# Latent attention: turning probabilities and queries in 64-row halves, with the groups placed between the two parts of the scores

## What was changed

- Each 128x128 block is turned as two 64-row halves, which go to different PSUM banks (`turn_halves`); a group now holds the blocks of both heads and fills two banks of three. ScalarE copies half 0 of every group out and VectorE half 1, in strips of 64 columns.
- There are fewer and larger groups: "full" and "diag" for a tile, two instead of four for the queries.
- `scores` is cut into `nope_scores` and `rope_scores`. TensorE's order in a step is now: full group of tile n-2, nope scores, (values), diag group of tile n-2, rope scores, queries; the step of tiles 0 and 2 is spread likewise over two tiles' scores. The orders of ScalarE and VectorE follow.
- A group begins when VectorE has emptied the group two before it and ScalarE the one just before it.

```diff
 class LatentGroups:
 
 
-    KEEP = 3
+
     LAG = 2
 
     def __init__(self):
-        self.number, self.on_act, self.order = {}, {}, {}
-        counts = [0, 0]
-        for key, act in self.listed():
+        self.number, self.by_act, self.by_dve = {}, {}, {}
+        for key in self.listed():
             self.number[key] = len(self.number)
-            self.on_act[key] = act
-            counts[act] += 1
-            self.order[key] = counts[act]
+            self.by_dve[key] = len(self.by_dve) + 1
+            self.by_act[key] = sum(k[0] != "inv" for k in self.number)
         self.keys = list(self.number)
 
     @staticmethod
     def of_tile(i):
 
-        r = i % 4
-        if i < 2:
-            return ["diag"]
-        if i < 4:
-            return ["diag0", "diag1"]
-        return ["full0", "full1"] + (["diag"] if r < 2 else ["diag0", "diag1"])
+        return ["diag"] if i < 4 else ["full", "diag"]
 
     def listed(self):
-        for n in range(4 * TILES + 8):
+        for n in range(4 * TILES + 6):
             p, i = divmod(n, TILES)
-            if self.LAG <= n < 4 * TILES + self.LAG:
-                u = n - self.LAG
-                for a, what in enumerate(self.of_tile(u % TILES)):
-                    yield ("turn", u, what), 1 - a % 2
+            u = n - self.LAG
+            turns = 0 <= u < 4 * TILES
+            if turns and u % TILES >= 4:
+                yield ("turn", u, "full")
+            if 1 <= p <= 4 and i == 1:
+                yield ("inv", p - 1, 0)
+            if turns:
+                yield ("turn", u, "diag")
             if p < 3 and i in (2, 4):
-                for part in range(2):
-                    yield ("q", p + 1, (i - 2) + part), 0
-            if 1 <= p <= 4 and i == 1:
-                yield ("inv", p - 1, 0), 0
+                yield ("q", p + 1, i // 2 - 1)
             if 1 <= p <= 4 and i == 5:
-                yield ("inv", p - 1, 1), 0
+                yield ("inv", p - 1, 1)
 
...
-    def t_bank(key):
-        return core.bank[4 + G.number[key] % G.KEEP]
+    def t_bank(key, half):
+        return core.bank[4 + (2 * G.number[key] + half) % 3]
...
         def emptied(eng, key):
-            eng.wait_ge(s["emptied_act" if G.on_act[key] else "emptied_dve"], G.order[key])
+            eng.wait_ge(s["emptied_act"], G.by_act[key])
+            eng.wait_ge(s["emptied_dve"], G.by_dve[key])
 
         def tile_emptied(eng, u):
-            for what in G.of_tile(u % TILES)[-2:]:
-                emptied(eng, ("turn", u, what))
+            emptied(eng, ("turn", u, "diag"))
 
         @block.tensor
         def _(pe):
             def begin(key):
                 n = G.number[key]
-                if n >= G.KEEP:
-                    emptied(pe, G.keys[n - G.KEEP])
-                return t_bank(key)
+                if n >= 2:
+                    pe.wait_ge(s["emptied_dve"], G.by_dve[G.keys[n - 2]])
+                if n >= 1:
+                    before = G.keys[n - 1]
+                    if before[0] == "inv":
+                        pe.wait_ge(s["emptied_dve"], G.by_dve[before])
+                    pe.wait_ge(s["emptied_act"], G.by_act[before])
+
+            def turn_halves(key, at, rows, width):
+                for half in range(2):
+                    part = slice(half * HEAD, (half + 1) * HEAD)
+                    mm = pe.transpose(t_bank(key, half)[0:width, at * HEAD:(at + 1) * HEAD], rows(part), c["ident"][part, part])
+                return mm
 
             def turn_q(p, part):
-                bank = begin(("q", p, part))
-                half = part % 2
-                for a in range(4):
-                    t = 4 * half + a
-                    if part < 2:
-                        mm = pe.transpose(bank[:, a * P:(a + 1) * P], Qn[:, t, 2 * p:2 * p + 2, :].rearrange("p h d -> p (h d)"), c["ident"])
+                key = ("q", p, part)
+                begin(key)
+                for t in range(TILES):
+                    if part == 0:
+                        mm = turn_halves(key, t, lambda rows: Qn[rows, t, 2 * p:2 * p + 2, :].rearrange("p h d -> p (h d)"), P)
                     else:
-                        mm = pe.transpose(bank[0:2 * ROPE, a * P:(a + 1) * P], Qr[:, t, 2 * p:2 * p + 2, :].rearrange("p h d -> p (h d)"),
-                                          c["ident"])
+                        mm = turn_halves(key, t, lambda rows: Qr[rows, t, 2 * p:2 * p + 2, :].rearrange("p h d -> p (h d)"), 2 * ROPE)
                 mm.then_inc(s["groups_ready"], 1)
 
-            def scores(u):
+            def nope_scores(u):
                 p, i = divmod(u, TILES)
                 if i == 0 and p:
-                    for part in range(4):
-                        emptied(pe, ("q", p, part))
+                    emptied(pe, ("q", p, 1))
                 q = slice(i * P, (i + 1) * P)
-                pieces = pieces_of_row(u)
-                for b, (at, k0, n) in enumerate(pieces):
+                for b, (at, k0, n) in enumerate(pieces_of_row(u)):
                     if pieces_before(u) + b >= 2:
                         pe.wait_ge(s["reduced"], 2 * (pieces_before(u) + b - 1))
                     for side in range(2):
                         rows = slice(side * NOPE, (side + 1) * NOPE)
                         pe.matmul(s_bank[side][:, at, 0:n], qnT[p % 2][rows, q], knT[rows, p, k0:k0 + n], start=True, stop=False)
+
+            def rope_scores(u):
+                p, i = divmod(u, TILES)
+                q = slice(i * P, (i + 1) * P)
+                pieces = pieces_of_row(u)
...
-            def turn(u):
+            def turn(u, what):
+                if not 0 <= u < U or what not in G.of_tile(u % TILES):
+                    return
+                key = ("turn", u, what)
                 i = u % TILES
-                r = i % 4
+                first, count = (0, 4) if what == "full" else (i - i % 4, i % 4 + 1)
                 pe.wait_ge(s["probs_ready"], 2 * u + 2)
-                for what in G.of_tile(i):
-                    bank = begin(("turn", u, what))
-                    sides = range(2) if what == "diag" else [int(what[-1])]
-                    first, count = (0, 4) if what.startswith("full") else (i - r, r + 1)
-                    for a, side in enumerate(sides):
-                        for k in range(count):
-                            at = (a * count + k) * P
-                            mm = pe.transpose(bank[:, at:at + P], probs[u % NP][side][:, (first + k) * P:(first + k + 1) * P], c["ident"])
-                    mm.then_inc(s["groups_ready"], 1)
+                begin(key)
+                for side in range(2):
+                    for k in range(count):
+                        cols = slice((first + k) * P, (first + k + 1) * P)
+                        mm = turn_halves(key, side * count + k, lambda rows: probs[u % NP][side][rows, cols], P)
+                mm.then_inc(s["groups_ready"], 1)
...
             for n in range(U + 6):
                 p, i = divmod(n, TILES)
-                if n < U and i not in (1, 3):
-                    scores(n)
-                    if i in (0, 2):
-                        scores(n + 1)
-                if G.LAG <= n < U + G.LAG:
-                    turn(n - G.LAG)
+                u = n - G.LAG
+                turn(u, "full")
+                if n < U and i in (0, 2):
+                    nope_scores(n)
+                    rope_scores(n)
+                if n < U and i >= 4:
+                    nope_scores(n)
+                if p >= 1 and i == 1:
+                    triangle_values(p - 1, 0, (3,)).then_inc(s["values_ready"], 1)
+                    spread(p - 1, 0)
+                if p >= 1 and i == 3:
+                    tile_emptied(pe, TILES * p - 1)
+                    pe.wait_ge(s["weighed"], 2 * p - 1)
+                    full_values(p - 1, (0, 1, 2, 3))
+                turn(u, "diag")
+                if n < U and i in (0, 2):
+                    nope_scores(n + 1)
+                    rope_scores(n + 1)
+                if n < U and i >= 4:
+                    rope_scores(n)
                 if p < PAIRS_ - 1 and i in (2, 4):
-                    for part in range(2):
-                        turn_q(p + 1, (i - 2) + part)
+                    turn_q(p + 1, i // 2 - 1)
+                if p >= 1 and i == 5:
+                    triangle_values(p - 1, 1, (0, 1, 2, 3)).then_inc(s["values_ready"], 1)
+                    spread(p - 1, 1)
                 if p < PAIRS_ and i == 7:
-                    tile_emptied(pe, n - 5)
                     tile_emptied(pe, n - 4)
                     if p >= 1:
                         pe.wait_ge(s["weighed"], 2 * p)
                     triangle_values(p, 0, (0, 1, 2))
-                if p >= 1 and i == 1:
-                    triangle_values(p - 1, 0, (3,)).then_inc(s["values_ready"], 1)
-                    spread(p - 1, 0)
-                if p >= 1 and i == 3:
-                    tile_emptied(pe, TILES * p - 2)
```

(133 more changed lines are left out.)

## The program it belongs to

```python
MLA_HEADS, MLA_NOPE, MLA_ROPE, MLA_V, CHUNK_2, Q_BLOCK = 8, 64, 32, 64, 64, 128
...
    scale = (MLA_NOPE + MLA_ROPE) ** -0.5
    key_chunk = jnp.arange(s) // CHUNK_2
...
    def block(args):
        qn, qp, i0 = args
        sc = (jnp.einsum('bqhd,bkhd->bhqk', qn, k_nope)
              + jnp.einsum('bqhd,bkd->bhqk', qp, k_pe)).astype(jnp.float32) * scale
        q_chunk = (i0 + jnp.arange(Q_BLOCK)) // CHUNK_2
        mask = key_chunk[None, :] <= q_chunk[:, None]
        sc = jnp.where(mask, sc, -jnp.inf)
        p = jax.nn.softmax(sc, axis=-1).astype(v.dtype)
        return jnp.einsum('bhqk,bkhe->bqhe', p, v)
```

## Where the time went without the edit

| what | us |
|---|---|
| median of 3 runs | 3326.69 (3325.76 to 3327.88) |
| the profiled execution's own time | 3334.11 |
| its span | 3332.4 |
| TensorE busy | 3124.0 (94%) |
| VectorE busy | 1869.1 (56%) |
| ScalarE busy | 1326.2 (40%) |
| mean granted TensorE clock | 0.974 of full |

### Profiler output for the unedited kernel

The page is one execution under the profiler, slowest core; times in us unless marked ns, Lnnn a source line. Parts: engine busy times, 40 slices in busy tenths (PEclk is TensorE's granted clock), DMA queues, the critical chain, the costliest instruction groups (busy, mean ns, idle before and its releaser), DMA issues. The chain is left out here.

```text
span 3332.4 us, 52582 instructions
## 1 busy us (share of the span) xinstructions
PE 3124.0 (94%) x20573; PEld 2515.4 (75%) x20573; DVE 1869.1 (56%) x3550; ACT 1326.2 (40%) x2419; POOL 395.9 (12%) x321
## 2 busy tenths in 40 slices
PE   7999997999999989979799999799989989999999
PEld 6896675888867767867588888488856678896567
DVE  5535747658647725774656556634366543435654
ACT  2006823648542134451356555411345430134442
POOL 0100201334330000020133324100000000000000
PEclk9999998999999989989899999899999999999999
DMA  7626325769866300012568667610000220100022
GB/s 224 162 69 176 133 95 204 304 274 388 330 245 180 115 22 1 25 40 102 214 248 333 271 243 292 235 34 27 26 17 1 108 103 21 39 26 17 1 75 90
DMA packets 204508, 459.28 MB, mean 138 GB/s; under 512 B 56355, under 2 KB 131447, under 8 KB 195577
## 3 DMA queue, kind: packets, MB, share of 16 engines
q1 hardware_dynamic: 185849, 389.04, 32.6%
q0 software_dynamic: 18432, 67.12, 5.3%
HBM read 381.17 MB, written 72.22 MB: 136 GB/s over the span
## 5 line engine op out<-in xcount | busy, mean ns | idle before, releaser
L1851 PE MATMUL psum<-high_in,e_rowsT_high 128*128 128x256 f32 (+1 forms) x1080 | 330.1, 324 | 5.4 <-DVE e_rowsT_low L175 5.4
L1852 PE MATMUL psum<-high_in,e_rowsT_low 128*128 128x256 f32 (+1 forms) x1080 | 326.4, 320 | 0.0
L175 POOL TENSOR_TENSOR low_down<-w_down,high_out 128x1024 fp32r<-128x1024 f32 x64 | 207.8, 3265 | 297.6 <-ACT high_out L1929 297.6
L1851 PEld LDWEIGHTS psum<-high_in,e_rowsT_high 128*128 128x128 f32 x1080 | 206.6, 191 | 22.3 <-issue 6.1
L1852 PEld LDWEIGHTS psum<-high_in,e_rowsT_low 128*128 128x128 f32 x1080 | 206.8, 191 | 16.2
L175 DVE TENSOR_TENSOR low_gate<-w_gate,high_in 128x1024 fp32r<-128x1024 f32 x128 | 148.0, 1218 | 7.4 <-ACT high_in L1929 7.0
L175 DVE TENSOR_TENSOR low_up<-w_up,high_in 128x1024 fp32r<-128x1024 f32 x128 | 147.9, 1217 | 0.0
L3783 DVE CUSTOM_DVE_ANT_0 mla_probs<-psum,mla_mask 128x512 f32<-128x512 f32 (+2 forms) x192 | 96.7, 554 | 72.8 <-PE psum L3654 62.8
L1856 PE MATMUL psum<-low_up,e_rowsT_high 128*128 128x256 f32 x720 | 130.5, 283 | 0.0
L1929 ACT ACTIVATE high_in<-w_gate 128x1024 fp32r<-128x1024 f32 x128 | 124.8, 1059 | 6.7 <-issue 6.7
L1929 ACT ACTIVATE high_out<-w_down 128x1024 fp32r<-128x1024 f32 x128 | 124.6, 1050 | 5.6 <-DMA w_down<-in_exp_w_down 5.5
(11 more groups left out here) (611 smaller groups left out, 7476.9 us busy)
## 6 DMA issues: line engine op xcount, KB each, us to landing
w_gate<-in_exp_w_gate SPq DMA_DIRECT2D x32, 2048.0 KB, 8.3
w_up<-in_exp_w_up SPq DMA_DIRECT2D x32, 2048.0 KB, 13.5
w_down<-in_exp_w_down SPq DMA_DIRECT2D x32, 2048.0 KB, 19.7
ada<-in_ada_w SPq DMA_DIRECT2D x24, 1024.0 KB, 7.8
expert_rows<-e_out POOLq DMA_DIRECT2D x47, 512.0 KB, 7.2
expert_rows<-zero_row SPq DMA_DIRECT2D x33, 512.0 KB, 6.9
token_rows<-x SPq DMA_DIRECT2D x32, 512.0 KB, 2.6
x<-token_rows SPq DMA_DIRECT2D x24, 512.0 KB, 6.8
```

Source lines behind the costliest of these rows:

```text
L175: return eng.tensor_tensor(low, whole, high, ALU.subtract)
L1851: pe.matmul(dst, rows_high[:, k, :], w_high[:, k, cols], start=(k == 0), stop=False)
L1852: pe.matmul(dst, rows_low[:, k, :], w_high[:, k, cols], start=False, stop=False)
```

## Forecast, written ahead of the run

The prediction took a loop of dependencies late in each pair, not TensorE's work, to set the pace. Most of 4 us saved a pair was hidden or lost in waits; some 2 us a pair later gave 15 us: 3342 us, range 3320 to 3360.

## Measured

New time over old: 1.0143, so slower.

| | before | changed kernel |
|---|---|---|
| median, us | 3327.28 (4 runs) | 3378.39 (4 runs, 3372.7 to 3380.9) |
| profiled execution's span, us | 3332.4 | 3377.6 |
| second attention, from the mask's start to the start of the last product of `weigh` | 154.5 (3074.8 to 3229.3) | 178.5 (3096.0 to 3274.5) |

The ratio is 1.0143 (95% interval 1.0131 to 1.0156): 1.4% slower, some 47 to 51 us, about 24 us in each of the two attentions of the profiled execution. The forecast was slower, 3342 us.

What follows compares the result with a forecast made beforehand.

Steps and rivals of the forecast that it cites:

- The halves: Latent attention's turnings: two row halves at once bring a block from about 0.11 to 0.055 us, 4 us a pair.
- Tile 7: Diagonal turnings ahead of its rope scores wait for a copy behind exponentials; rope scores end at 3175.7, 2.1 us later.
- The step up to tile 2: Diagonal turnings in tiles 0 and 1 wait likewise, one for VectorE's two products; tile 2 comes 0.4 us later.
- The sum: Whole kernel: some 2 us a pair later, eight pairs in two layers, 15 us slower; chance of slower 0.7.
- the 0.4 us given back: From tile 2 to tile 6 of a pair, shorter turnings were to give about 0.4 us back.
- the step from one middle pair to all eight: The some 2 us read for one pair were taken for eight pairs in two layers, 15 us.
- The other side: Waits shorter than followed, so 3 us a pair of saved turning comes through: 3303 us; chance of faster 0.2.

## Afterwards

### Why the prediction was wrong

The kernel became 1.4% slower (3378.39 us against 3327.28). Slower was forecast, and for a wait that is there; but 15 us were forecast and 51 us measured, and more than the size was missing: what the large groups cost wherever they stand was not in the sum.

**Main cause.** A group of turned blocks now fills two of three PSUM banks, so TensorE may not begin the next until ScalarE has emptied this one; and by the new placement the rope scores stand behind that wait, while ScalarE's copy stands behind its exponentials. In the second layer's attention the turnings wait 23.0 us for ScalarE's copies, 3.2 us before. Taken apart on the chip: the groups of two banks, with the copies shared alike between ScalarE and VectorE, cost 34.5 us without the rest of the change (3365.56 against 3331.04 us). Turning in halves on top of them gives back 18.6 us (3346.94 us). The placement between the parts of the scores on top of both costs about 30 us (ratio 1.0143 against 1.0052). Almost all of those 30 us hang on two places in ScalarE's order: with the placement kept, and only ScalarE's copies of the full groups moved ahead of the exponentials of tiles 6 and 7, the kernel took 3349.11 us (ratio 1.0054).

**The halves: right.** The prediction said that a block turned as two 64-row halves takes 0.055 us of TensorE instead of 0.11, 4 us a pair of heads. Eight blocks take 0.71 us instead of 1.09, both with the tail of the last. TensorE's busy time in the second attention fell from 147.2 to 136.8 us, only 2.6 us a pair, but at a lower granted clock (0.94 instead of 0.99). With nothing but two copies of ScalarE moved, the clock was 0.98 and the busy time 131.4 us, 4.0 us a pair less than before. In the changed kernel the 10.4 us cover less than a third of the growth of TensorE's idle time (7.3 to 41.7 us).

**Tile 7: right.** Forecast was that its rope scores end 2.1 us later, since the copy they wait for stands behind ScalarE's exponentials; the trace has 6.97 us for the tile instead of 4.67, 2.3 us more. The step up to tile 2 was sized rightly too: 0.4 us later forecast, 0.6 measured (12.83 us from the end of tile 7's rope scores instead of 12.25).

**The sum: the step that failed.** The prediction added 2.1 us in tile 7 and 0.4 us up to tile 2, let shorter turnings give 0.4 us back from there to tile 6, and took this for each of eight pairs (17 us; it wrote 15). Wrong are the 0.4 us given back and the step from one middle pair to all eight.
- From tile 2 to tile 6 a middle pair gives nothing back but loses 0.8 us (21.43 us instead of 20.65). Read from the end of one tile 7's rope scores to that of the next, the pair takes 41.2 us instead of 37.6: 2.3 us in tile 7, but also 0.75 in tile 6 (7.75 instead of 7.0 us), 0.4 in tile 5, and 0.2 before. In tile 6 the full group waits for both products of `weigh` (1.1 us at 3156.04), where a group three places back used to be asked for; over the stage that is 7.5 us of waiting. The scores wait for VectorE 8.8 us instead of 3.2: from the end of tile 6's rope scores to the start of tile 7's nope scores it takes 1.59 us in both kernels, with 0.7 us of turnings in between instead of 1.3, so shorter turnings give nothing there.
- The pairs aren't alike. The first tiles, up to the end of tile 7's rope scores in the first pair, take 5.5 us longer (29.2 and 23.6 us), the next two pairs 3.6 us each, the last pair 7.2, and the end, where no scores are left to fill a wait, 4.0 us. So 24 us in all, of which two middle pairs like the one that the prediction read make up 7.3. The ends of the rope scores in tile 7, where the values start, in the first, third and last pair of the changed kernel:

```profile
3125.16 2.04 PE L3679 MATMUL psum<-mla_probsT,mla_v 128*64 128x128 f32 x24
...
3207.60 1.53 PE L3679 MATMUL psum<-mla_probsT,mla_v 128*64 128x128 f32 x24
...
3251.46 1.53 PE L3679 MATMUL psum<-mla_probsT,mla_v 128*64 128x128 f32 x24
```

and of the first and last pair before, where turnings follow them:

```profile
3098.44 1.53 PE L3669 MATMUL psum<-consts,mla_probs 128*128 128x128 f32 x12
...
3210.22 1.53 PE L3669 MATMUL psum<-consts,mla_probs 128*128 128x128 f32 x12
```

- TensorE's granted clock, about 0.99 of full in this attention before, is 0.94 now. The prediction left it out. Tile 5's nope scores of the last pair, for one, take 2.93 us where they take 1.56 in the pair before.

So 2 us a pair should have been 3.6 in the middle of the stage, and 6 us a pair over the whole stage (24 us over four).

**A loss that was not seen.** The prediction charged the groups of two banks only where they meet ScalarE's exponentials and VectorE's products of `weigh`, and put the mere hand-over at nothing. With the placement undone and the halves kept, 3300 to 3330 us were expected; it took 3346.94. There TensorE stops 0.78 us between the full and the diagonal group in tiles 6 and 7 while the copy is made, and its turnings wait 22.8 us for copies in the second attention, 3.2 before. In the Trainium skill, "TensorEngine Tiling (Array Packing)", Gotcha 1: PSUM Pressure says that row tiles have to write to different banks and so put more pressure on PSUM; the trace agrees with its 22.8 us. But with whole turnings in the same pairs of banks there are 21.4 us of such waits too, so they come with the two banks for a group and not only with halves.

**The other side.** The way out named in the prediction, that 3 us a pair of the saved turning come through and the kernel gets faster, does not show. The halves do bring 18.6 us in eight pairs with the old placement, 2.3 us a pair, and 27 us, 3.4 a pair, with the new one, but that is less than the groups of two banks and the placement cost.

**Left open.** How much of the 24 us an attention is the clock can only be bounded: the rows of the second attention that took longer than the same work at the full clock took some 8.6 us longer in all, and some 2 us before, so by this estimate the clock makes up at most some 7 us, less what falls into waits. The equal sharing of the copies between ScalarE and VectorE was not run apart from the groups of two banks. A fourth bank for turned groups was not tried.

### What to carry over

Before two engines are made to meet more often over fewer, larger buffers, follow each hand-over back through the other engine's program order: a 0.6 us copy that stands behind 2.1 us of exponentials is a 2.6 us copy for whoever waits. Ask of a placement what stands directly behind the wait: the wait of 1.83 us ahead of tile 7's rope scores cost its whole length, and moving two copies in one queue was worth as much here (about 30 us) as undoing the whole placement. And work out a loop of dependencies at both ends of the stage too, not only in its middle.

### What the runs showed of the hardware

- Float32 turnings of 64 rows work side by side: sixteen halves, into two banks in turn, take 0.71 us where eight whole turnings take 1.09. In the old placement with halves the busy time of TensorE in the second attention is 138.1 us, with whole turnings 148.0.
- In each placement the one profiled execution with halves has the lower granted clock. With the old placement it was 1.00 of full in the second attention with whole turnings (148.0 of 170.7 us busy) and 0.95 with halves (138.1 of 163.1), with the new one 0.97 and 0.94. But with ScalarE's two copies moved it was 0.98 with halves, so halves alone don't settle it. In the changed kernel's end of the second attention the granted clock averages 0.60 to 0.72 of 2.4 GHz from 3255 to 3270 us, so a part of it runs at 1.2 GHz. TensorE had idled 3.80 us there before 3257.44; `spread` takes 1.52 us, 1.04 us in the middle of the stage. Such an idle time is not followed by a lower clock each time: after the 3.30 us before 3172.36 it stayed at 1.00, after the 3.30 us before 3213.58 it was 0.66 from 3215 to 3220. The end:

```profile
3257.44 0.91 PE L3620 MATMUL psum<-consts,mla_probs 64*128 64x64 f32 x12 [3.80 <-ACT mla_probsT L157]
...
3261.82 1.52 PE L3702 MATMUL psum<-consts,mla_inv 128*64 128x128 f32 x16
3264.41 0.72 PE L3620 MATMUL psum<-consts,mla_probs 64*128 64x64 f32 x16 [1.07 <-DVE s_latentT L3781]
```
